# Two reorderings in a two-block transformer kernel: row sums and gate tiles in the layer embedding, slab rounding in attention

### Which function is being tuned?

```python
# first block, end of each layer i ("layer embedding")
gate = jax.nn.sigmoid(rmsnorm(x, ple_norm[i]) @ w_ple_gate[i])
x = x + gate * (p[i] @ w_ple[i])

# second block, attention of each layer: 6 heads, 4 query blocks of 128 tokens each
s = jnp.einsum('bhqd,bkhd->bhqk', q_blk, k).astype(jnp.float32) * scale
s = jnp.where(k_pos[None, :] <= q_pos[:, None], s, -jnp.inf)
p = jax.nn.softmax(s, axis=-1).astype(v.dtype)
return jnp.einsum('bhqk,bkhd->bqhd', p, v)
# then x = x + concat(y_a, y_b, attention) @ w_out[l]
```

### Which lines change?

Three edits. In the layer embedding TensorE takes the sum over partitions before the first gate tile's products, not between the two halves of the first four tiles. VectorE reads gate tile 4, and then each next gate tile ahead of the embedding product of the one before, as it already does for tiles 0 to 3. In attention ScalarE rounds the three output-projection slabs at units 4, 8 and 12, not 4, 5 and 6.

```diff
-            def first_units(B, L, n, t, k):
+            def first_units(B, L, n, t, k, sum_done=False):
                 ready = xl_wait(B, L, k)
                 for half in range(2):
-                    if half:
+                    if half and not sum_done:
                         sum_squares(B, L, k)
...
-                first_units(Block1, L, S_PLE + 2, T_PLE + KT, 3)
+                sum_squares(Block1, L, 3)
+                first_units(Block1, L, S_PLE + 2, T_PLE + KT, 3, sum_done=True)
...
-                    if c in (4, 5, 6):
-                        ahead(Block2, L, S2_KVB + c - 4, 1)
+                    if c in (4, 8, 12):
+                        ahead(Block2, L, S2_KVB + c // 4 - 1, 1)
...
+                gate_tile(4)
                 for j in range(4, KT):
-                    gate_tile(j)
+                    if j < KT - 1:
+                        gate_tile(j + 1)
                     gated_embedding(j)
```

### What does the profiler show before the change?

The page is one execution under the profiler, slowest core; times in us unless marked ns, Lnnn a source line. Parts: engine busy times, 40 slices in busy tenths (PEclk is TensorE's granted clock), DMA queues, the critical chain, the costliest instruction groups (busy, mean ns, idle before and its releaser), DMA issues.

```text
span 3684.2 us, 44085 instructions
## 1 busy us (share of the span) xinstructions
PE 3561.5 (97%) x15600; PEld 2815.4 (76%) x15600; DVE 1797.9 (49%) x2086; ACT 1006.2 (27%) x1289; POOL 1408.9 (38%) x583
## 2 busy tenths in 40 slices
PE   8999999999998999999999999899999999899997
PEld 6888766788887888876678888775788887578886
DVE  6441236764425543232766431767381636737164
ACT  3222223222223322222422222343321124332111
POOL 4444322344443444432234444331244433125442
PEclk9999999999999999999999999999999999899998
DMA  4333321233332333322123332231233322123331
GB/s 139 97 97 109 92 57 52 70 96 97 97 102 86 89 99 96 105 80 57 58 76 96 97 103 97 74 75 25 64 97 97 97 90 69 36 58 97 97 97 63
DMA packets 496156, 311.44 MB, mean 85 GB/s; under 512 B 41784, under 2 KB 454811, under 8 KB 496027
## 3 DMA queue, kind: packets, MB, share of 16 engines
q1 hardware_dynamic: 494460, 307.47, 27.8%
q10 hardware_dynamic: 1567, 2.18, 0.2%
HBM read 305.94 MB, written 3.67 MB: 84 GB/s over the span
## 4 chain that ended last, share of the span: by engine, by line
issue 61%; POOL 25%; PE 12%; POOLq 1%; DVE 0%; DMA 0%; ACT 0%; DVEq 0%; ACTq 0%
POOL wl L477 25%; PE bank L495 2%; PE bank L500 2%; PE bank L499 2%; PE bank L514 2%; PE bank L518 2%; PE bank L520 1%; PE mb L559 0%; PE mb L1095 0%; POOLq L476 0%; PE bank L1068 0%; POOLq L474 0%; PE bank L521 0%; DVE y_sb L2173 0%; DMA raw<-in_w_out_dram 0%
## 5 line engine op out<-in xcount | busy, mean ns | idle before, releaser
L477 POOL TENSOR_TENSOR wl<-raw,wh 128x1024 fp32r<-128x1024 f32 x576 | 1408.2, 2447 | 2221.4 <-ACT wh L1207 2220.2
L1207 ACT ACTIVATE wh<-raw 128x1024 fp32r<-128x1024 f32 x576 | 608.1, 1057 | 1547.5 <-PE bank L495 709.6
L514 PE MATMUL bank<-xh,wh 128*128 128x512 f32 x2400 | 942.8, 393 | 0.0
L518 PE MATMUL bank<-xl,wh 128*128 128x512 f32 x2400 | 938.1, 391 | 0.0
L520 PE MATMUL bank<-xh,wl 128*128 128x512 f32 x2100 | 821.6, 391 | 0.0
L514 PEld LDWEIGHTS bank<-xh,wh 128*128 128x128 f32 x2400 | 453.6, 189 | 109.3 <-issue 13.9
L518 PEld LDWEIGHTS bank<-xl,wh 128*128 128x128 f32 x2400 | 453.6, 189 | 93.3
L495 PE MATMUL bank<-hh,wh 128*128 128x512 f32 (+1 forms) x1216 | 473.2, 389 | 0.0
L500 PE MATMUL bank<-hh,wl 128*128 128x512 f32 (+1 forms) x1216 | 473.0, 389 | 0.0
L499 PE MATMUL bank<-hl,wh 128*128 128x512 f32 (+1 forms) x1216 | 473.0, 389 | 0.0
L520 PEld LDWEIGHTS bank<-xh,wl 128*128 128x128 f32 x2100 | 396.7, 189 | 83.4
(11 more groups left out here) (364 smaller groups left out, 3431.1 us busy)
## 6 DMA issues: line engine op xcount, KB each, us to landing
raw<-in_ffn_wi_dram SPq DMA_DIRECT2D x176, 512.0 KB, 3.6
raw<-in_mlp_w_dram SPq DMA_DIRECT2D x128, 512.0 KB, 3.7
raw<-in_w_in_dram SPq DMA_DIRECT2D x102, 512.0 KB, 3.5
raw<-in_ffn_wo_dram SPq DMA_DIRECT2D x88, 512.0 KB, 3.5
raw<-in_w_out_dram SPq DMA_DIRECT2D x32, 512.0 KB, 3.7
raw<-in_w_ple_gate_dram SPq DMA_DIRECT2D x16, 512.0 KB, 3.2
raw<-in_w_a_dram SPq DMA_DIRECT2D x8, 512.0 KB, 3.2
raw<-in_w_b_dram SPq DMA_DIRECT2D x8, 512.0 KB, 3.3
```

The source lines that it names most:

```text
L477: gp.tensor_tensor(wl[j][:], raw[j % RAW_SLOTS][:], wh[j][:].bitcast(F32), ALU.subtract)\
L514: first = pe.matmul(out[0:width, :], h[:, c:c + width], rh[:, k, :], start=k == 0, stop=False)
L518: pe.matmul(out[0:width, :], h[:, c:c + width], rl[:, k, :], start=False, stop=False)
L1207: act.activation(wh[n % SPLIT_SLOTS][:], raw[n % RAW_SLOTS][:], ACT.Copy).then_inc(s.hi_ready, 1)
```

### How long did it take before?

| what | us |
| --- | --- |
| median of 3 runs | 3674.08 (3672.44 to 3674.89) |
| the profiled execution's own time | 3686.01 |
| its span | 3684.2 |
| TensorE matmul busy | 3561.5 (97%) |
| VectorE busy | 1797.9 (49%) |
| GpSimd busy | 1408.9 (38%) |
| ScalarE busy | 1006.2 (27%) |

### Did it help?

Change in run time: -0.24%.

| | before | after |
| --- | --- | --- |
| median of 20 runs each, us | 3674.58 (3671.03 to 3686.64) | 3665.98 (3661.65 to 3678.61) |
| span of the profiled execution, us | 3684.2 | 3672.2 |
| mean granted clock over the span | 0.977 | 0.979 |

The ratio is 0.9976, with a 95% interval of 0.9966 to 0.9986: 8.6 us less by the medians, where 32 were forecast. The measured time lies outside the range of 3632 to 3654 us.

The account below looks back on a forecast made before the run. TensorE, busy 97% of the span, was taken as the bound, so gains could come only from its stops or low clock. 3674 - 15 (embedding) - 17 (attention) = 3642 us, range 3632 to 3654.

Parts of the forecast that it names:

- 15 us for the layer embedding: Layer embedding, both layers: 7.5 us saved per layer by the early sum and the swapped order of the last four tiles.
- 17 for attention: Attention, both layers: 9 us saved in one, slightly less or more in the other, by rounding one slab per head.
- TensorE doesn't stop for the late sum, but 9.49 us later, for a gate tile's bank.: Layer embedding: VectorE waits 10.15 us for the sum; TensorE stops later, 9.49 us at the next block's first tile.
- With the sum first, the first half of the gate tiles ends 5 us earlier.: Layer embedding: VectorE and ScalarE no longer 10 us late, gate tiles still at TensorE's pace; first half ends 5 us earlier.
- The new order frees the third tile's bank before TensorE asks, so the 9.49 us stop goes.: Last four gate tiles: swapped order takes two sigmoid waits, frees the third bank before 2360.8; the 9.49 us stop goes.
- VectorE's chain from the last addition to the next sum starts 8.5 us earlier, 7.5 us net per layer.: End of layer embedding: unchanged chain starts about 8.5 us earlier; TensorE waits 4 to 5 us, not 1.56; 7.5 us net.
- With one slab rounded per head, no rounding meets a slab in flight.: Attention: ScalarE's 5.45 us stand before a slab still on its way, with exponentials queued behind it, never happens.
- Two heads then cost 11.5 us and 1 to 2 for the roundings, 8 to 9 us gained per layer.: Attention's early heads: two heads, 22.3 us before, cost 11.5 plus 1 to 2 for roundings; 9 us gained in one layer.
- The other way: GpSimd's splits now meet VectorE, and the stops move rather than go.: Gate stretch rival: splits meet VectorE, late roundings hold up exponentials at low clock; ends at 3683 us; slower 0.02.

### Why the prediction missed

The change made the kernel 0.24% faster (ratio 0.9976, interval 0.9966 to 0.9986), 8.6 us where 32 had been forecast. The direction came true; both large terms of the sum, 15 us for the layer embedding and 17 for attention, were too high.

In the layer embedding VectorE's chain ends the stretch, and GpSimd holds that chain up, before the change as after it: seven VectorE operations of 0.5 to 0.7 us take 2.3 to 2.8 us because GpSimd forms the low part of a weight slab at the same time (a split); the kernel before has six of 2.0 to 2.8 us in the same stretch. The edits shortened the stretch by 3.6 us per layer. Cutting these splits from 1024 to 16 columns in the changed kernel shortened it by a further 7.3 and 9.3 us.

In attention the first heads run at 1.2 GHz behind a stop of 1.63 us that the change leaves alone; without that stop both attentions took 35.5 and 35.7 us, where the changed kernel has 41.8 and 46.9.

Of what did come, the embedding edits alone gave the ratio 0.9973 (0.9962 to 0.9985) and the attention edit alone 0.9988 (0.9977 to 1.0), so the larger part is the embedding's by the medians, though the intervals overlap. Multiplied, the two give 0.9961, a larger gain than the 0.9976 of both together.

Point by point:

- *TensorE doesn't stop for the late sum, but 9.49 us later, for a gate tile's bank.* Right, and the change cut this stop to 2.8 us and 1.1 (2.8 and 2.5 in the other layer).
- *With the sum first, the first half of the gate tiles ends 5 us earlier.* Wrong, the first step that failed. VectorE got the sum about 10 us sooner and then waited 8.90 us for the first gate tile's products. From ScalarE's last copy of an embedding tile to the end of the fourth addition it took 32.4 us before and 30.7 after: 1.7 us. The estimate had followed the products and the sigmoids, and had priced VectorE's operations at 0.7 us. Three of them there cost 2.8, 2.8 and 2.3, and the kernel before had 2.8, 2.7 and 2.4 in their place. With the splits cut to 16 columns the same stretch took 27.6 us with the late sum and 26.1 with the early one. So the early sum is worth 1.5 to 1.7 us there, and 4.8 of the 32.4 belonged to the splits, which the change does not touch: the estimate had set an end without splits against a start with them.
- *The new order frees the third tile's bank before TensorE asks, so the 9.49 us stop goes.* The direction was right, the size wrong: VectorE came to the third tile behind four stretched operations, and its bank was 2.8 us late; two more stood between the third tile and the fourth, whose bank was 1.1 us late. With the sum back in its old place and the new order kept, the two stops were 4.0 and 0.2 us (4.0 and 0.9 in the other layer). With GpSimd's splits cut from 1024 to 16 columns in this stretch the stop vanished, the next norm's sum came 7.3 and 9.3 us sooner, and the kernel took 3652.4 us, ratio 0.9915 (0.9894 to 0.9937). With the same cut and none of the edits, it was a stop of 0.4 us and ratio 0.9938 (0.9919 to 0.9957). So a stop of that size needed both the splits and the old order; the late sum alone did not make it.
- *VectorE's chain from the last addition to the next sum starts 8.5 us earlier, 7.5 us net per layer.* It started 3.3 us earlier, and the sum came 3.6 us earlier. TensorE waited 4.0 us there (2.6 in the other layer) and ran behind it at a granted clock of 0.66 over 5 us, where it had been 1.00; this the prediction had said. With the sum back in its old place and the new order kept, the sum came 2.4 us earlier; the early sum added 1.2.
- *With one slab rounded per head, no rounding meets a slab in flight.* Right: after the change no such wait is left in attention, and TensorE's stop of 5.5 us is gone.
- *Two heads then cost 11.5 us and 1 to 2 for the roundings, 8 to 9 us gained per layer.* Wrong, the second step that failed. The forecast priced the early heads by the later ones, which run at full clock. The second head of the first layer took 8.3 us, and in the second layer TensorE ran at 0.53 for 20 us. In eight attentions with the new placement, from four kernels, the length was 41.8 to 47.2 us, mean 44.5; in six with the old, from three kernels, 42.2 to 50.3, mean 46.0. The means differ by 1.5 us, less than the lengths scatter, and the attention edit alone took 4 us off the kernel: about 2 us per layer, not 8.5. At low clock the slab in flight has time to land (ScalarE then waited 1.7 us, not 5.5, and TensorE 0.3). At full clock the stop is real, 4.7 to 5.5 us of TensorE with a low clock behind it, but the new placement has a low clock as well, behind the early stop. Moving the rounding of the scan tiles from the second unit to the fourth took away a stop of 1.63 us at the start, kept the clock at 2.4 GHz through the heads, and brought both attentions to 35.5 and 35.7 us and the kernel to 3655.9 us, ratio 0.994 (0.9921 to 0.9958).
- *The other way: GpSimd's splits now meet VectorE, and the stops move rather than go.* This rival named the cause, but as something that the change would bring. It was there before, and the sum gave it no term.

The Trainium skill describes the contention on the page "SBUF — State Buffer", section "Who interferes with whom": VectorE and GpSimd share a pair of SBUF ports, the instruction that starts first keeps it to its end, and a VectorE instruction with two SBUF inputs is held up by a GpSimd instruction that reads SBUF, one with at most one such input outside the two-port modes is not. The trace agrees. The products and additions whose inputs are both in SBUF (0.69 us alone) take up to 2.8 us beside a split of 2.4; the reads of gate tiles, with one input in PSUM, take 0.68 to 0.69 us throughout, also inside a split. The seventh long operation, the rounding of x (0.48 us alone, 2.6 beside a split), has one full-size input in SBUF; whether it ran in a two-port mode the trace does not show.

On the clock, the same skill's page "TensorE: Matmul & The Clock Gate", section "What's actually happening", says that "the default state is throttled, and activity releases the throttle". The attentions with and without the early stop agree in kind: the granted clock went to 0.50 behind a stop of 1.63 us in 13 attentions of 14, and stayed at 1.00 in the two without the stop. But activity did not release it at once: in the second attention of the changed kernel TensorE was busy for all of 20 us at a granted clock of 0.53.

What stays open: how the gain of the embedding edits splits between the early sum and the order of the tiles. The traces say 1.2 and 2.4 us per layer; the timings, with the sum back at 0.9992 (0.998 to 1.0004) against 0.9976, leave room for a larger part of the sum. Open too is why the early stop left the clock alone in one attention of 14, and what the placement of the slabs is worth once that stop is gone.

### What carries over to other kernels?

Before pricing a chain of VectorE operations, look at the spread of one operation's lengths: if equal shapes take 0.7 us here and 2.8 there, something on GpSimd is in the sum, and moving waits about gains little until that is moved. And take both ends of an estimate with the same operation lengths. Do not price a slow stretch by what the same work costs in a fast one without reading the granted clock of both; a stop removed inside a low-clock stretch may be worth nothing. And look for the stop that comes ahead of the low clock: here removing a 1.6 us stop took 13 us off the changed kernel, where removing the 5.5 us stops had taken about 4 off the kernel before.

### What did the runs show of the hardware?

Behind a stop of only 1.63 us TensorE's clock went to the lower level in 13 attentions of 14, and in the changed kernel the first heads then took 8 to 11 us, not 5.9; taking the stop away made the two attentions 6.1 and 11.4 us shorter. The low clock can last long though TensorE does not stop: a granted clock of 0.53 over 20 us in which it was busy throughout. Equal programs differ here by themselves: the same attention code took 41.9 or 47.0 us from one layer to the other.

A VectorE product or addition of 128x512 with both inputs in SBUF takes 0.69 us alone and up to 2.8 beside a GpSimd subtraction of 2.4 us; it ends 0.3 to 0.6 us after that. With the subtractions cut to 16 columns all of them took 0.7 us.
